# Rotary embedding: partner rows by SBUF-to-SBUF transfers in place of permutation products on TensorE

## The diff under test

The partner rows of a tile are copied by eight transfers of 16 partitions each, from the tile in SBUF to the buffer `turned` in SBUF, issued by SyncE between the loads of weights. The permutation products, and the filler products (`keep_busy`) before the fifth of them, are gone. VectorE multiplies `turned` by the sine table in place, where it read PSUM before. `turned` has two buffers; a tile n of 2 or more may be fetched once the tile n - 2 has been rotated (`roped`).

```diff
+        swapped = m.sem("swapped_even"), m.sem("swapped_odd")
...
+        def swap(sp, n):
+            for a in range(0, P, 32):
+                for to, frm in ((a, a + 16), (a + 16, a)):
+                    sp.dma_start(turned[to:to + 16, n % 2, :], ropes[n][frm:frm + 16, :])                      .then_inc(swapped[n % 2], 16)
...
             for i in range(15):
                 next_load(k, sp, g0 + i)
+                if i == 6:
+                    sp.wait_ge(kv_sum, 4)
+                    for n in range(2):
+                        sp.wait_ge(q_left, n + 1)
+                        swap(sp, n)
+                if i == 9:
+                    for n in range(2, 4):
+                        sp.wait_ge(q_left, n + 1)
+                        sp.wait_ge(roped, n - 1)
+                        swap(sp, n)
+                if i == 11:
+                    sp.wait_ge(kv_done, 6)
+                    sp.wait_ge(roped, 3)
+                    swap(sp, 4)
             sp.wait_ge(table_in, 16)
+            sp.wait_ge(swapped[0], 3 * 128)
+            sp.wait_ge(swapped[1], 2 * 128)
...
-            def swap(n):
-                if n < 4:
-                    pe.wait_ge(q_left, n + 1)
-                else:
-                    pe.wait_ge(kv_done, 6)
-                pe.wait_ge(kv_log, 2)
-                if n == 4:
-                    pe.wait_ge(q_left, 7)
-                    keep_busy(k, pe, ring[0], 3)
-                if n >= 2:
-                    pe.wait_ge(sin_ready, n - 1)
-                pe.matmul(k.ps[:, (2, 4)[n % 2], :], mat(k, "swap"), ropes[n], start=True, stop=True)\
-                  .then_inc(swapped, 1)
...
-                if i == 3:
-                    swap(0)
-                    swap(1)
-                if i == 5:
-                    swap(2)
-                    swap(3)
-                    swap(4)
...
             def rope(n):
                 x = ropes[n]
-                dve.wait_ge(swapped, n + 1)
+                dve.wait_ge(swapped[n % 2], 128 * (n // 2 + 1))
...
-                if n >= 2:
-                    dve.wait_ge(roped, n - 1)
-                dve.tensor_tensor(turned[:, n % 2, :], k.ps[:, (2, 4)[n % 2], :], table[:, 1, :], ALU.mult)\
+                dve.tensor_tensor(turned[:, n % 2, :], turned[:, n % 2, :], table[:, 1, :], ALU.mult)\
                    .then_inc(sin_ready, 1)
```

More of the change, by code:

```diff
@@ L2386, in latent_heads @@
         (table_in, qa_done, q_hi, q_lo, q_sq, q_sum, q_log, q_rs, kv_done, kv_sq, kv_sum, kv_log, kv_rs, kv_val,
-         kv_hi, kv_lo, out_done, q_left, k_left, swapped, sin_ready, cos_ready, roped, tap, qr_hi, qr_lo, kr_hi,
+         kv_hi, kv_lo, out_done, q_left, k_left, sin_ready, cos_ready, roped, tap, qr_hi, qr_lo, kr_hi,
          kr_lo) = (m.sem(n) for n in (
              "table_in", "qa_done", "q_hi", "q_lo", "q_sq", "q_sum", "q_log", "q_rs", "kv_done", "kv_sq", "kv_sum",
-             "kv_log", "kv_rs", "kv_val", "kv_hi", "kv_lo", "out_done", "q_left", "k_left", "swapped", "sin_ready",
+             "kv_log", "kv_rs", "kv_val", "kv_hi", "kv_lo", "out_done", "q_left", "k_left", "sin_ready",
              "cos_ready", "roped", "tap_done", "rope_q_hi", "rope_q_lo", "rope_k_hi", "rope_k_lo"))
+        swapped = m.sem("swapped_even"), m.sem("swapped_odd")
         g0 = k.chunk
```

## What the kernel has to compute

```python
def rotate_segment(x, ang):
    x1, x2 = jnp.split(x, 2, axis=-1)
    cos = jnp.cos(ang).astype(x.dtype)
    sin = jnp.sin(ang).astype(x.dtype)
    return jnp.concatenate([x1 * cos - x2 * sin, x2 * cos + x1 * sin], axis=-1)

def axial_rope(x, ang_row, ang_col):
    xr, xc = jnp.split(x, 2, axis=-1)
    return jnp.concatenate([rotate_segment(xr, ang_row), rotate_segment(xc, ang_col)], axis=-1)
```

## The kernel as it stood

| what | value |
|---|---|
| median of 3 runs | 3231.85 us (3228.0 to 3233.87) |
| profiled execution, its own time | 3231.16 us |
| its span in the trace | 3229.3 us |
| TensorE (PE) busy | 3143.0 us, 97% |
| VectorE (DVE) busy | 1731.0 us, 54% |
| ScalarE (ACT) busy | 1243.9 us, 39% |
| busy from 1510 to 1520 us: PE, DVE, ACT | 10.00, 9.00, 2.86 us |
| busy from 1520 to 1530 us: PE, DVE, ACT | 9.83, 9.69, 3.45 us |
| busy from 1530 to 1540 us: PE, DVE, ACT | 10.00, 8.56, 9.77 us |
| granted TensorE clock in each of these | 1.00 of full speed |
| store of 256 KB to DRAM, issue to landing | 2.1 us |
| load of 512 KB of weights, issue to landing | 3.4 us |

### Profiler output for the unedited kernel

The page is one execution under the profiler, slowest core; times in us unless marked ns, Lnnn a source line. Parts: engine busy times, 40 slices in busy tenths (PEclk is TensorE's granted clock), DMA queues, the critical chain, the costliest instruction groups (busy, mean ns, idle before and its releaser), DMA issues. The chain is left out here.

```text
span 3229.3 us, 44156 instructions
## 1 busy us (share of the span) xinstructions
PE 3143.0 (97%) x18492; PEld 2507.3 (78%) x18492; DVE 1731.0 (54%) x2491; ACT 1243.9 (39%) x1819; POOL 205.4 (6%) x241
## 2 busy tenths in 40 slices
PE   8999999999999999999999999999999999999998
PEld 6888886777788886877777788886777777788886
DVE  4446755555654455686876533334774334543435
ACT  4333433333533333323664333223574334342323
POOL 0000200121100000000000000000312420000000
PEclk9999999999999999999999999999999999999999
DMA  3325431000232263332002223332222011132232
GB/s 139 98 98 178 167 101 61 19 2 8 92 98 97 94 223 132 114 98 79 27 1 98 85 98 98 98 105 72 85 85 79 29 41 66 66 104 95 96 98 72
DMA packets 75510, 282.22 MB, mean 87 GB/s; under 512 B 8368, under 2 KB 8496, under 8 KB 74288
## 3 DMA queue, kind: packets, MB, share of 16 engines
q1 hardware_dynamic: 75312, 279.39, 25.9%
HBM read 273.07 MB, written 6.29 MB: 87 GB/s over the span
## 5 line engine op out<-in xcount | busy, mean ns | idle before, releaser
L172 DVE TENSOR_TENSOR wlo<-raw,whi 128x1024 fp32r<-128x1024 f32 x447 | 551.9, 1235 | 1122.8 <-ACT whi L167 1122.6
L167 ACT ACTIVATE whi<-raw 128x1024 fp32r<-128x1024 f32 x447 | 473.7, 1061 | 1122.3 <-PE ps L196 1118.0
L194 PE MATMUL ps<-h_hi,wlo 128*128 128x512 f32 (+1 forms) x1824 | 724.5, 397 | 22.8 <-DVE wlo L172 12.7
L195 PE MATMUL ps<-h_lo,whi 128*128 128x512 f32 (+1 forms) x1824 | 706.9, 388 | 0.0
L196 PE MATMUL ps<-h_hi,whi 128*128 128x512 f32 (+1 forms) x1824 | 706.8, 387 | 0.0
L194 PEld LDWEIGHTS ps<-h_hi,wlo 128*128 128x128 f32 x1824 | 343.7, 188 | 106.5 <-issue 26.5
L195 PEld LDWEIGHTS ps<-h_lo,whi 128*128 128x128 f32 x1824 | 344.0, 189 | 71.0 <-issue 5.3
L196 PEld LDWEIGHTS ps<-h_hi,whi 128*128 128x128 f32 x1824 | 343.7, 188 | 70.3
L194 PE MATMUL ps<-mid_hi,wlo 128*128 128x512 f32 (+1 forms) x680 | 263.0, 387 | 0.0
L196 PE MATMUL ps<-mid_hi,whi 128*128 128x512 f32 (+1 forms) x680 | 262.8, 387 | 0.0
L195 PE MATMUL ps<-mid_lo,whi 128*128 128x512 f32 (+1 forms) x680 | 262.8, 387 | 0.0
(11 more groups left out here) (655 smaller groups left out, 4806.3 us busy)
## 6 DMA issues: line engine op xcount, KB each, us to landing
raw<-in_wstream SPq DMA_DIRECT2D x447, 512.0 KB, 3.4
mod_ring<-in_wmod SPq DMA_DIRECT2D x48, 512.0 KB, 4.4
c_rows<-in_c_rows SPq DMA_DIRECT2D x3, 1024.0 KB, 6.8
x<-in_x_t SPq DMA_DIRECT2D x4, 512.0 KB, 8.2
x_saved<-x SPq DMA_DIRECT2D x1, 2048.0 KB, 9.9
x<-x_saved SPq DMA_DIRECT2D x1, 2048.0 KB, 8.0
mix_saved_d<-x SPq DMA_DIRECT2D x1, 2048.0 KB, 9.5
out<-x SPq DMA_DIRECT2D x8, 256.0 KB, 2.1
```

The costliest lines, as they stand in the source:

```text
L167: act.activation(k.whi[:, n % SPLIT, :], k.raw[:, n % RAW, :], ACT.Copy).then_inc(k.hi_ready, 1)
L172: dve.tensor_tensor(k.wlo[:, n % SPLIT, :], k.raw[:, n % RAW, :], k.whi[:, n % SPLIT, :].bitcast(F32), ALU.subtract).then_inc(k.split_read ...
L194: pe.matmul(out, wlo, hi, start=first, stop=False)
L195: pe.matmul(out, whi, lo, start=False, stop=False)
```

## Measured

The edit hardly moved the run time (+0.23%).

The kernel after the change takes 3237.82 us (median of 10 runs, 3234.7 to 3241.99); the kernel before took 3231.36 us in the runs beside it (3228.0 to 3233.87). The ratio is 1.0023, with a 95% interval of 1.0015 to 1.0031: slower by 6.5 us in the medians (0.20%), by 4.8 to 10 us by the interval. The profiled span is 3237.6 us, against 3229.3 before.

The account below looks back on a forecast made before the run. TensorE was taken to bound the kernel, but VectorE to end the head stage with it; tile 4's 3.6 us lateness, partly absorbed by shorter waits, left about 1.5 us, giving 3233.5 us, range 3229 to 3242 us.

Parts of the forecast that it names:

- What bounds the stage: Head stage: VectorE's last convolution taps and TensorE's last two fillers end it together; TensorE could be some 6.8 us early.
- What VectorE could win back: Head stage: VectorE's 1.15 us wait before 1536.93 us and about 1 us of smaller waits absorb part of the lateness.
- How late the transfers are: SyncE's queue: eight issues of 0.43 us take 3.4 us; tile 4 lands near 1531.5 us, 3.6 us late.
- The landing time: Transfers on SyncE's queue: landing 2.1 us after issue, taken from a 256 KB store.
- What a wait of TensorE costs: Head stage: TensorE's 6.8 us turn into waiting; no cost of that waiting was given.
- The sum: Head stage: tile 4 comes 3.6 us late, waits absorb part, stage ends about 1.5 us later; forecast 3233.5 us.
- The likeliest case: Whole kernel: time within 0.2% of before, chance 0.79.
- The rival with issues of 0.8 us: SyncE's queue: 16-row issues cost 0.8 us or more, tiles 8 us apart, 3244 us; slower by over 0.2%: chance 0.18.
- The weight loads: Loads queued behind the swaps on SyncE have about 9 us of slack and stay harmless.

## Looking back

### Why the prediction held in its range, and where it missed

**Main cause, as measured.** The kernel became slower by 6.5 us (ratio 1.0023), mainly because VectorE, which ends the head stage together with TensorE, had to wait 3.21 us and 4.06 us for the transfers of the fourth query tile and of the key tile, which are tiles 3 and 4 when counted from 0. With a buffer for each tile, so that all 40 transfers could be issued early, the waits were gone and the kernel took 3231.64 us (ratio to before 1.0004, 0.9994 to 1.0014). With one transfer for a tile in place of eight, and the waits for the rotations left in, it took 3230.76 us (0.9998, 0.9989 to 1.0007). So the loss is eight serial issues for each tile behind a dependence on the rotation two tiles earlier. A second, smaller part, 1.5 us, is TensorE's clock after its wait at the stage's end.

**What bounds the stage: right.** The prediction held that VectorE and TensorE end the stage together, so that 6.8 us less work on TensorE would become waiting. TensorE waited 5.46 us for banks in the middle of the stage and 3.71 us at its end, where it had waited 0.30 us. With the products put back as dead work beside the transfers, the stretch from a common row ahead of the stage's rotations to the first maximum of the attention was 71.69 us (71.59 us without them).

**What VectorE could win back: right in the main.** The forecast was 1.15 us and about 1 us of smaller waits behind it. Behind it stood one wait, of 0.62 us, so 1.77 us were won back. With a buffer for each tile the stage ended 1.90 us earlier than before the change.

**How late the transfers are: the step that failed.** The prediction took 0.43 us for an issue, from one row of a 512 KB weight load, and had only tile 4 late, by 3.6 us. The issues of 16 rows came mostly 0.62 or 0.63 us apart, 0.70 us on average in the run of tiles 2 and 3, and two tiles were late, by 7.27 us in sum. The landing time was about right (2.1 us taken, 2.0 us measured as the median).

Two things follow from the longer issues. Tile 3 is issued right behind tile 2 on one queue, from 1517.98 us on, and came at 1530.50 us, when VectorE had been ready since 1527.30 us. With 15 issues of 0.43 us and a landing of 2.0 us it would have come at some 1526.4 us, in time: an estimate from these rows. And the queue was still busy, with tile 3 and then with two delayed weight loads, when tile 4 was released at 1527.30 us; its first issue came 3.0 us later. The prediction looked at tile 4 as if the queue were free. With the queue free at that moment and the measured 6.33 us from the first issue to VectorE's start, tile 4 would have come at some 1533.6 us, 1.0 us after VectorE was ready for it (1532.59 us). So about 3.0 of the 7.27 us are the busy queue: an estimate from these rows.

**What a wait of TensorE costs: left out.** The prediction let TensorE's time turn into waiting and stopped there. After the 3.71 us of waiting at the stage's end the granted clock was 0.50 of full speed (1.2 GHz) from 1567 to 1570 us, and the first scores of the attention came late: VectorE waited 3.13 us for them, not 1.51 us. With four more filler products (products whose results nobody reads) before the stage's end the clock was 1.00 and the wait 1.51 us. The Trainium skill, page "TensorE: Matmul & The Clock Gate", section "What's actually happening", says that the clock is passed at full or half rate by how busy the array has lately been; the trace agrees, with 1.00 before the wait and 0.50 after it. The same loss stood in the kernels with own buffers and with one transfer for a tile, where VectorE waited 2.87 and 3.17 us. Their stages end 1.90 and 1.41 us earlier than before the change, and this loss takes back 1.2 and 1.5 us of it.

**The sum.** Predicted: 3.6 us late less 2.1 us absorbed, 1.5 us slower, 3233.5 us. Measured in the traces: 7.27 us late less 1.77 us won back, and 1.5 us for the clock, 7.0 of the 7.1 us by which the stretch grew. The measured 3237.82 us lies 4.3 us above the forecast. It is inside the range of 3229 to 3242 us by the range's width, and not because the sum was right: the lateness was half of what came, and the clock stood at nothing. The likeliest case was no change beyond 0.2%; the change was slower by 0.23% (0.15% to 0.31%), at that edge or past it. The rival with issues of 0.8 us (3244 us) named the right mechanism, tiles that follow each other at the pace of their issues. They came 5.3 and 6.2 us apart, not 8, as the issues lay between its 0.8 us and the forecast's 0.43 us.

**The weight loads: right.** They were delayed, and ScalarE's rounding of one chunk had to wait for its load until 1517.35 us. But it began 18.3 us after the common row, as before the change.

### What to carry to other kernels

Price a group of transfers by the number of issues times the time from one to the next on its queue, plus one landing, and lay the queue out in order of time, with whatever was issued ahead of it and the loads that it pushes back; a transfer that depends on the work done with an earlier one waits for that whole sum, not for a landing alone. Work taken from the busiest engine gains little where another ends the stage with it, and the idle time left behind can cost time itself, through the clock. If rows must be exchanged by transfers, fetch each tile as soon as its source is written, into a buffer of its own: here that brought the kernel back to the time before, but not below it. Own buffers together with fillers at the stage's end were not run; by the waits for the first scores, 2.87 and 1.51 us, they would save about 1.4 us more, an estimate.

### What the runs showed of the hardware

- An issue on SyncE's queue did not get longer with the bytes: 16 rows of 2 KB within SBUF took 0.59 us (median), 128 rows of 2 KB within SBUF 0.50 us (0.470 to 0.596), a weight load of 128 rows of 4 KB from DRAM 0.33 us (median; 0.43 us for the one at the start of the kernel before). So 32 KB cost more of the queue than 256 KB or 512 KB. Why was not tried.
- A 32 KB transfer within SBUF landed 2.0 us after its issue (median; the eight of the key tile 2.7 us), a 256 KB one 2.4 us. The Trainium skill, page "DMA: Bandwidth & Descriptors", section "Anatomy of one DMA — SWDGE (gpsimd) path", gives about 2.0 us of fixed time for a transfer on GpSimd's path. No run here used that path; on SyncE's the 2.0 us measured for a small transfer are the same size.
- VectorE's product with the sine table took nearly the same time from SBUF (683 to 694 ns) as from PSUM (683 to 684 ns).
